# A two-layer trunk step: gate and up products by seven block products, the down product in its own loop

### What is the reference?

```python
D_MODEL, D_FF = 1024, 2816

def rmsnorm(x, g):
    return x * lax.rsqrt(jnp.mean(x * x, axis=-1, keepdims=True) + EPS) * g

def conv_ffn(h, w_gate, w_up, w_conv, b_conv, w_down, buf):
    g = h @ w_gate
    g, new_buf = causal_dwconv(g, w_conv, buf)        # three taps
    a = jax.nn.gelu(g + b_conv) * (h @ w_up)
    return a @ w_down, new_buf

# in each layer, behind the mixer
x = x + rmsnorm(mix, norm_mix_post)
h = rmsnorm(x, norm_ffn_pre)
f, buf_new = conv_ffn(h, w_gate, w_up, w_conv, b_conv, w_down, buf0)
x = x + rmsnorm(f, norm_ffn_post)
```

### What does the change do?

For ten of the eleven groups (the first stays as it was), gate and up are each made by a seven-product block scheme. A product is a weight block of 512 by 256 features in two halves either way and the input in two halves of features and two of tokens (516). Each block product is 4 feature tiles by 3 terms by 2 chunks of 258 tokens, 24 matmuls; 14 of them make a group's gate and up. Input terms (t1 to t4) are summed and split once per layer, the sums of weight blocks (s1, s2, s4 and one difference) once per group and matrix, by VectorE; products are combined out of PSUM by `take` and `copy_first`. The hidden activations are stored to DRAM. The down product is a loop of its own behind this one, with its weights and the activations loaded in two buffers. `acc` serves as room for gate, convolution, weight rings and partial sums meanwhile; the normed x is scaled in `acc` itself, for which the stores of x must be done first. The order of products in a matrix is such that the seventh follows the fifth at once, with the second behind it.

Where the diff is cut stands "...".

```diff
+HALF, QUARTER, KH = TOK // 2, TOK // 4, KD // 2
+BLOCKS = 7
+B_TERM = KH * HALF
+AT_T1, AT_T2, AT_RING = 0, B_TERM, 2 * B_TERM
+AT_T4 = AT_RING + 2048
+REST_COLUMNS = AT_T4 + B_TERM
...
+        t1, t2, t4 = term(AT_T1), term(AT_T2), term(AT_T4)
+        b11, b21 = ([at_lo(t, k) for t in (T.hh, T.hl)] for k in range(2))
+        t3, b22 = ([at_hi(t, k) for t in (T.hh, T.hl)] for k in range(2))
+        moving = [b11, t2, t1, t3, b21, b22, t4]
+        ring = [[four(t[:, AT_RING + 512 * s:AT_RING + 512 * s + 512]) for t in (T.wh, T.wl)] for s in range(4)]
+        ring += [[four(own[:, at + TOK * r:at + TOK * r + 512]) for r in range(2)] for at in (0, 2 * TOK, HALF)]
+        a_block = [[feed.raw[b][:, KH * k:KH * k + KH, P * m:P * m + P] for m in range(2) for k in range(2)] for b in range(2)]
+        s1, s2 = ([four(raw_d[:, 1024 * b + 512 * n:1024 * b + 512 * n + 512]) for b in range(2)] for n in range(2))
+        s4 = [four(accf[:, (2 + b) * TOK + HALF:(2 + b) * TOK + HALF + 512]) for b in range(2)]
+        standing = [[a_block[b][0], s2[b], s1[b], a_block[b][2], a_block[b][1], s4[b], a_block[b][3]] for b in range(2)]
+        place_of = ((0, 1, 2), (3, 2, 1))
+        in_pair = (0, 1, 2, 1, 0, 2, 1)
...
+                def load_chunk(n, r):
+                    sp.wait_ge(a_ready, 2 * n - 2)
+                    load_a(n, r)
+                    sp.wait_ge(lo_d, n - 1)
+                    load_down(n, r)
...
                 def next_hi(c, k):
                     act.wait_ge(was_scaled, KD * c + k + 1)
-                    act.activation(cut(T.hh, k, c), scaled[k % 2], ACT.Copy).then_inc(n_hi, 1)
...
+                def block_high(w, i, s):
+
+                    n = 2 * i + w
+                    if isinstance(n, int) and n == 0:
+                        if s < 4:
+                            act.wait_ge(made[s // 2], 1)
+                        elif s < 6:
+                            act.wait_ge(term_lo1, 1)
+                        else:
+                            act.wait_ge(term_lo, 2)
                     else:
-                        if more:
-                            split(0, g + 1)
-                        gelu(0, g)
-                        if more:
-                            split(1, g + 1)
-                    split_down(g)
-                    if queries is not None and not more:
-                        query_hi(0)
-                        query_hi(1)
-                    tile(1, g)
+                        act.wait_ge(block_made, BLOCKS * n - BLOCKS + s + 1)
+                    if s in (1, 2, 3, 5):
+                        act.wait_ge(summed, 4 * n + {1: 3, 2: 1, 3: 2, 5: 4}[s])
+                    else:
+                        act.wait_ge(landed[w], 16 * i + 32)
+                    act.activation(ring[s][0], standing[w][s], ACT.Copy).then_inc(block_hi, 1)
+
+                def copy_first(w, i):
+                    act.wait_ge(block_made, BLOCKS * (2 * i + w) + 1)
+                    act.wait_ge(*((taken, 11 * i + 5) if w else (multiplied, 3 * i + 2)))
+                    act.activation(two(first_p), pair(place_of[w][0]), ACT.Copy).then_inc(copied, 1)
+
+                def copy_corner(i):
+                    act.wait_ge(block_made, 2 * BLOCKS * i + 5)
+                    act.wait_ge(conved, 2 * i + 2)
+                    act.wait_ge(kept, 2 * i + 2)
+                    act.activation(two(gate[:, 2:2 + HALF]), pair(0), ACT.Copy).then_inc(copied, 1)
+
+                def group(i, more):
+                    copy_first(0, i)
+                    for s in range(4):
+                        block_high(1, i, s)
+                    copy_corner(i)
+                    for s in range(4, BLOCKS):
+                        block_high(1, i, s)
+                    copy_first(1, i)
                     if more:
-                        split(2, g + 1)
-                    gelu(1, g)
+                        block_high(0, i + 1, 0)
+                    gelu(0, i + 1, conv_of[0])
                     if more:
-                        split(3, g + 1)
+                        block_high(0, i + 1, 1)
+                    gelu(1, i + 1, conv_of[1])
+                    if more:
+                        for s in range(2, BLOCKS):
+                            block_high(0, i + 1, s)
...
                 def query_hi(m):
                     act.wait_ge(queries.landed[m % 4], 16 * (m // 4) + 16)
                     if m < 4:
-                        act.wait_ge(made[m], GROUPS)
+                        act.wait_ge(made_d, KD * CHUNKS)
...
+                    for m in range(4):
+                        query_hi(m)
...
+                def group(i, more):
+                    for s in range(6):
+                        block_low(1, i, s)
+                    keep(1, i + 1, taken, 11 * i + 3, gate_of[1])
+                    keep(0, i + 1, taken, 11 * i + 4, gate_of[0])
+                    block_low(1, i, 6)
                     if more:
-                        split(0, g + 1)
-                        split(1, g + 1)
-                    pool.wait_ge(hi_d, g + 1)
-                    pool.tensor_tensor(down_l, raw_d, down_h, ALU.subtract).then_inc(lo_d, 1)
-                    keep(1, g)
-                    if more:
-                        split(2, g + 1)
-                        split(3, g + 1)
-                    elif queries is not None:
-                        for m in range(2):
-                            pool.wait_ge(q_hi, m + 1)
-                            pool.tensor_tensor(q_l[m], queries.raw[m], q_h[m], ALU.subtract).then_inc(q_lo, 1)
-
-                with pool.Fori(0, GROUPS - 1) as g:
-                    group(g, True)
-                group(GROUPS - 1, False)
+                        for s in range(BLOCKS):
+                            block_low(0, i + 1, s)
...
+                def block_product(w, i, s):
+
+                    pe.wait_ge(block_lo, BLOCKS * (2 * i + w) + s + 1)
+                    p, (w_hi_s, w_lo_s), (h, l) = place_of[w][in_pair[s]], ring[s], moving[s]
+                    for k in range(KH):
+                        for n, (a, x) in enumerate(((w_hi_s, h), (w_hi_s, l), (w_lo_s, h))):
+                            for q in range(2):
+                                ins = pe.matmul(T.ps[:, 2 * p + q, 0:QUARTER], a[:, k, :],
+                                                x[:, k, QUARTER * q:QUARTER * q + QUARTER],
+                                                start=s < 3 and k == 0 and n == 0, stop=k == KH - 1 and n == 2,
+                                                skip_group_check=s >= 3)
+                    ins.then_inc(block_made, 1)
+
+                def group(i):
+                    first = isinstance(i, int) and i == 0
+                    if first:
+                        pe.wait_ge(gate_in, 2)
+                    else:
+                        pe.wait_ge(copied, 3 * i - 1)
+                    block_product(0, i, 0)
+                    if first:
+                        pe.wait_ge(multiplied, 2)
+                        pe.wait_ge(term_lo, 1)
+                    else:
+                        pe.wait_ge(taken, 11 * i - 1)
+                    block_product(0, i, 1)
+                    if first:
+                        pe.wait_ge(term_lo1, 1)
+                    else:
+                        pe.wait_ge(taken, 11 * i)
+                    block_product(0, i, 2)
+                    pe.wait_ge(taken, 11 * i + 1)
+                    if first:
+                        pe.wait_ge(term_lo, 2)
+                    block_product(0, i, 3)
+                    pe.wait_ge(copied, 3 * i + 1)
+                    block_product(0, i, 4)
+                    pe.wait_ge(taken, 11 * i + 2)
+                    block_product(0, i, 5)
+                    pe.wait_ge(taken, 11 * i + 3)
+                    if first:
+                        pe.wait_ge(term_lo, 3)
+                    block_product(0, i, 6)
+                    block_product(1, i, 0)
+                    pe.wait_ge(taken, 11 * i + 4)
+                    block_product(1, i, 1)
+                    pe.wait_ge(taken, 11 * i + 5)
+                    block_product(1, i, 2)
+                    pe.wait_ge(taken, 11 * i + 6)
+                    block_product(1, i, 3)
+                    pe.wait_ge(copied, 3 * i + 3)
+                    block_product(1, i, 4)
+                    pe.wait_ge(taken, 11 * i + 7)
+                    block_product(1, i, 5)
+                    pe.wait_ge(taken, 11 * i + 8)
+                    block_product(1, i, 6)
...
+                group(0)
+                with pe.Fori(1, CHUNKS) as i:
+                    group(i)
+                down(0, 0)
+                with pe.Fori(0, CHUNKS // 2 - 1) as i:
+                    for r in range(2):
+                        down(2 * i + 1 + r, 1 - r)
+                down(CHUNKS - 1, 1)
...
+                    if n in (0, KD, 2 * KD, 2 * KD + KH):
```

(203 more changed lines are left out.)

229 lines of the change are left out of this document (148 added, 81 removed).

### What does the profiler show before the change?

The page is one execution under the profiler, slowest core; times in us unless marked ns, Lnnn a source line. Parts: engine busy times, 40 slices in busy tenths (PEclk is TensorE's granted clock), DMA queues, the critical chain, the costliest instruction groups (busy, mean ns, idle before and its releaser), DMA issues. The chain is left out here.

```text
span 2849.4 us, 49034 instructions
## 1 busy us (share of the span) xinstructions
PE 2738.2 (96%) x20082; PEld 2641.8 (93%) x20082; DVE 1529.2 (54%) x2419; ACT 922.1 (32%) x1718; POOL 529.6 (19%) x281
## 2 busy tenths in 40 slices
PE   8999989899999999999898999988999999999997
PEld 7999978799999999999797888878999999999996
DVE  4077367576444444444843677775764444444436
ACT  5226534453111111111523666564521111111113
POOL 1212133003222222221001121210032222222210
PEclk9999979999999999999999999999999999999998
DMA  5111121233111111111412131243321111111103
GB/s 186 45 41 32 31 61 33 78 98 101 45 44 44 44 44 44 44 51 37 121 45 71 60 95 62 74 173 111 105 88 45 44 44 44 44 45 58 44 0 121
DMA packets 183743, 185.12 MB, mean 65 GB/s; under 512 B 10501, under 2 KB 168965, under 8 KB 183520
## 3 DMA queue, kind: packets, MB, share of 16 engines
q1 hardware_dynamic: 183604, 183.22, 20.7%
HBM read 150.90 MB, written 32.57 MB: 64 GB/s over the span
## 5 line engine op out<-in xcount | busy, mean ns | idle before, releaser
L1379 DVE TENSOR_TENSOR acc<-acc,ps 128x1032 f32<-128x1032 f32 x144 | 177.1, 1230 | 231.9 <-PE ps L132 231.9
L132 PE MATMUL ps<-midlo,rest0wh 128*128 128x344 f32 x984 | 209.2, 321 | 0.0
L132 PE MATMUL ps<-mix_out1lo,rest1wh 128*128 128x344 f32 x984 | 209.0, 321 | 0.0
L132 PE MATMUL ps<-midhi,rest0wl 128*128 128x344 f32 x984 | 208.6, 320 | 0.0
L132 PE MATMUL ps<-mix_out1hi,rest1wh 128*128 128x344 f32 x984 | 208.6, 320 | 0.0
L132 PE MATMUL ps<-midhi,rest0wh 128*128 128x344 f32 x984 | 208.5, 320 | 0.0
L132 PE MATMUL ps<-mix_out1hi,rest1wl 128*128 128x344 f32 x984 | 208.5, 320 | 0.0
L1940 PE MATMUL ps<-mix_in0hi,in0wh 128*128 128x344 f32 x600 | 196.6, 328 | 3.3 <-DVE mix_in0lo L1770 2.8
L1940 PE MATMUL ps<-mix_in0hi,in0wl 128*128 128x344 f32 x600 | 192.3, 320 | 0.0
L1940 PE MATMUL ps<-mix_in0lo,in0wh 128*128 128x344 f32 x600 | 192.3, 320 | 0.0
L132 PEld LDWEIGHTS ps<-midhi,rest0wl 128*128 128x128 f32 x984 | 165.6, 188 | 0.0
(11 more groups left out here) (526 smaller groups left out, 6593.0 us busy)
## 6 DMA issues: line engine op xcount, KB each, us to landing
wraw<-in_w_ffn_gate SPq DMA_DIRECT2D x22, 1024.0 KB, 5.3
wraw<-in_w_ffn_up SPq DMA_DIRECT2D x22, 1024.0 KB
wraw<-in_w_ffn_down SPq DMA_DIRECT2D x22, 1024.0 KB, 4.8
wraw<-x_scratch SPq DMA_DIRECT2D x96, 172.0 KB, 2.9
x_scratch<-acc SPq DMA_DIRECT2D x72, 172.0 KB, 3.0
wraw<-in_w_in_even SPq DMA_DIRECT2D x24, 512.0 KB, 4.0
wraw<-in_w_in_odd SPq DMA_DIRECT2D x24, 512.0 KB, 4.1
sr_values<-in_cache_v SPq DMA_DIRECT2D x16, 512.0 KB, 6.7
```

Of the source, the lines that this page charges most:

```text
L132: ins = pe.matmul(ps[:, 3 * r + c, 0:CH], w, h[:, c * CH:(c + 1) * CH], start=first and n == 0, stop=last and n == 2)
L1379: dve.tensor_tensor(a, a, region(T.ps, m % 2), ALU.add).then_inc(collected, 1)
```

### How long did it take before?

| what | value |
|---|---|
| time, median of 3 runs | 2851.34 us (2847.26 to 2855.43) |
| profiled execution, span | 2849.4 us |
| TensorE matmuls busy | 2738.2 us (96%), 20082 instructions |
| VectorE busy | 1529.2 us (54%) |
| ScalarE busy | 922.1 us (32%) |
| GpSimd busy | 529.6 us (19%) |
| DMA moved | 185.12 MB, mean 65 GB/s |

### Did it help?

Run time went up by 1.3%.

| | before | after |
|---|---|---|
| time, median of 4 runs | 2851.74 us (2847.26 to 2855.43) | 2889.81 us (2883.1 to 2893.09) |
| ratio, 95% interval | | 1.013 (1.0113 to 1.0148) |
| profiled execution, span | 2849.4 us | 2881.3 us |
| TensorE busy, matmuls | 2738.2 us, 20082 | 2681.8 us, 21042 |
| VectorE / GpSimd busy | 1529.2 / 529.6 us | 1782.1 / 759.6 us |

What follows compares the result with a forecast made beforehand. The prediction took matmuls on TensorE to bound the kernel where the change acts. From 2851 us it took 89 for matmuls and added 18 for pauses: 2780, given as 2784, range 2758 to 2822 in 8 of 10 cases.

Steps and rivals of the forecast that it cites:

- The matmuls: Gate and up of ten groups, two layers: 5760 matmuls of 344 columns become 6720 of 258, 909 to 820 us.
- the way to the other side: Block products: weight loads don't hide behind 258 columns; at 0.14 us products take 941 us, kernel near 2900; slower 0.12.
- the waits inside a group seem to have half a product of slack: Within a block group: other engines keep up by estimate, with waits seeming to have half a product of slack.
- 20 us of VectorE work in a group: Block group: VectorE has about 20 us of half-width work, against 41 us of TensorE products, by estimate.
- The start of the block products: First block group of each layer: a pause of about 2 us waiting for its terms and sums.
- Between the loops: Between block and down loops, per layer: 4 us pause for last add, multiply, then two differences of 1.2 us.
- scaling x in place: Scaling in place, per layer: a pause of 1 to 2 us waiting for the stores of x.
- the query weights: ScalarE, per layer: a pause of 1 to 3 us from four query weights ahead of the kept rows.
- its pauses: All forecast pauses, at the start, between loops, scaling and query weights: about 18 us in both layers.

Runs made afterwards that it cites:

- the form that took 2778.0 us: Changed kernel with all reorderings together, its start ordered again (GpSimd's first low part, first multiply and gate's next weight sums moved): 2778.0 us, ratio 0.9739.
- the order mended in all places: Changed kernel with ninth product's add before second convolution, eleventh's before up's weight sums, later low part between loops, reordered start: 2782.0 us, ratio 0.9755.

### Why was the prediction wrong?

The main cause: in each group of block products TensorE waits 2.8 us for an add out of PSUM that VectorE has queued behind a convolution, and runs at half clock for a while behind the wait. The convolutions are that long because VectorE stands while GpSimd works. Moving that one add ahead of the convolution took the kernel from 2889.8 to 2801.3 us, from 1.3% slower than before to 1.7% faster; leaving the order and cutting GpSimd's instructions to 8 of 128 columns took it to 2799.8 us.

- **The matmuls: right.** The forecast was 0.122 us for one of 258 columns (0.417 ns a column and 0.015), 820 us for 6720, 89 less than before. They take 0.1205 where nothing pauses (2821 in 340 us with the add moved), 810 us, 99 less. Weight loads hide; the way to the other side that the forecast named, 0.14 us a matmul, did not happen.
- **The failing step: "the waits inside a group seem to have half a product of slack".** It rested on 20 us of VectorE work in a group, each instruction at the time it takes alone, and no queue was laid out against the products. With GpSimd's work cut, VectorE was busy 21.0 us a group; in the real kernel 28.1. The sixth product's add, two convolutions and the ninth's must fit into the 11.6 us of four block products (products seven to ten). With GpSimd cut they took 10.1 us (836.08 to 846.14), half a product to spare indeed. With GpSimd at work they take 14.2 us (890.29 to 904.53): 2.6 us too many, plus the hand-over, the pause of 2.83. It was not a want of VectorE time: with the add moved VectorE is busy 69% of a stretch without pauses (235.03 of 340 us), with the pauses 62%.
- **The hold-up itself.** While GpSimd runs an instruction on SBUF, some VectorE instructions stand until it ends: 8 columns took 4.67 us beside one of 4.64 (in the form that took 2778.0 us), and 1032 columns 5.53 instead of 1.23 beside one of 4.87. Adds with an operand in PSUM kept 0.69 us (180 of them, 0.681 to 0.694), with GpSimd busy half of the time. The Trainium skill, page "SBUF — State Buffer", section "SBUF: two separate sides", says that the two engines share a port pair under an exclusive lock held for the whole instruction, taken by VectorE when it has two SBUF inputs or is in a two-port mode. The trace agrees on all of these rows, which have two SBUF inputs or one; in which mode an instruction ran, no row tells.
- **The clock: left out.** The forecast had pauses cost their length alone. A group took 45.0 us in the first layer: 40.5 of matmuls, 2.8 of pause, and 1.7 on the mean lost to stretches at a granted clock of 0.50; in the second layer 45.4, with 2.0 lost. With the pause filled by 24 more matmuls the clock stayed at 1.00 and the kernel took 2864.1 us, 26 less with more work. By the Trainium skill, page "TensorE: Matmul & The Clock Gate", section "What's actually happening", the clock gate follows the array's activity and an idle array goes back to half clock; the run with the pause filled agrees.
- **The start of the block products: mis-sized.** About 2 us a layer were forecast; 3.2, 1.5 and 8.3 us were measured in the first layer, 13 in sum, and 3.2, 0.3 and 8.3 in the second. VectorE makes terms, their low parts, weight sums for later products and a stretched sum (5.15 us for 512 columns) ahead of the multiply or add that is needed. Another order took 15 us off in both layers.
- **Between the loops: mis-sized by the same hold-up.** 4 us were forecast, 8.1 measured; 3.9 with GpSimd's subtract put later, and a kernel of 2880.7 us, 9 less, with overlapping intervals.
- **Right or nil:** scaling x in place had 1 to 2 us and cost none (the first classic product's wait is for VectorE's multiply, not for a store), the query weights had 1 to 3 us and cost none (0.8 us of waiting there, as before).

The sum, over both layers of the profiled execution: 99 us less of matmuls; 67.5 + 16.3 + 6.4 + 1.8 = 92 us of pauses; the span grew by 32, so some 39 us are left, for which the lower clock is the only cause found. Nine groups at 1.7 and nine at 2.0 make 33 of them. The starts may be the rest (the granted clock is 0.85 from 700 to 720 us), which no run priced alone.

With the order mended in all places the kernel takes 2782.0 us (2778.0 in the last form), where the forecast had put it (a sum of 2780, 2784 given). In part that is luck: its pauses are 25 us and not 18, and its matmuls cost 10 us less than forecast.

### What carries over to other kernels?

A cut in the bottleneck engine's work is worth its length only if every instruction that hands a buffer back comes in its own queue before the bottleneck engine needs it: lay out the queue of the helper engine against the products, with long work behind short releases. Count a VectorE instruction that works only on SBUF at its own time plus, at worst, that of the GpSimd instruction it may meet, however few columns it has. Price an idle stretch of TensorE with the slow stretch behind it, not alone.

### What did the runs show that was not expected?

Pauses of equal length did not cost the same clock. After the pauses of 2.8 us that end at 727.5 and 816.0 us the next one followed in 43.6 us, so almost no clock was lost; after the other 14 that have a successor, in both layers, it took 44.8 to 46.3 us. Three pauses, with the busy time and the granted clock (third from last) of the 5.8 us behind each:

```profile
816.03 0.50 PE L1295 MATMUL ps<-midhi,rest0wh 128*128 128x258 f32 x2 [2.82 <-DVE acc L1625]
816.03:821.80 5.77, 5.76 (x48) 5.77 (x49) 4.66 (x6) 1.74 (x3) 2.95 (x2) 1.00 0.00 0
...
904.65 0.80 PE L1295 MATMUL ps<-midhi,rest0wh 128*128 128x258 f32 x2 [2.83 <-DVE acc L1625]
...
950.89 0.50 PE L1295 MATMUL ps<-midhi,rest0wh 128*128 128x258 f32 x2 [2.82 <-DVE acc L1625]
950.89:956.70 5.81, 5.81 (x36) 5.81 (x37) 4.75 (x6) 1.73 (x3) 1.99 (x2) 0.71 0.00 0
```

Behind the first the clock stayed at 1.00; behind the second it was 0.50 from the first pair on, which takes 0.80 us. Behind the third the first pair takes 0.50 us as behind the first, and yet the pairs from 951.77 to 954.77 start 0.43 us apart: the fall came 0.9 us after the pause had ended. What decides between them, no run here tells.

GpSimd was slowed as well: its low part of 512 columns took 1.54 us on the mean, and 1.27 at the least.
